# Twelve of the 28 down matmuls of each attention item move between the next item's scores and this item's values

## What was changed

Of the down matmuls behind each item's values, twelve are issued between the next item's scores and this item's values. The number issued up to the end of the loop (300) and in all (352) is the same. The count `done`, by which VectorE places its residual adds, is taken over the same order.

```diff
-FILL = [24, 0, 28, 28, 28, 28, 28, 28, 48, 60]
+FILL = [24, 0, 16, 16, 16, 16, 16, 16, 36, 48]
+
+AHEAD = [12] * NI
...
                 for k in range(NI):
                     if k + 1 < NI:
                         scores(s, k + 1)
+                    fill(AHEAD[k])
                     values(s, k)
...
                 for k in range(NI):
-                    done = sum(FILL[:2 + k])
+                    done = sum(FILL[:2 + k]) + sum(AHEAD[:k + 1])
```

## The computation

```python
def layer(x, ...):
    u = rms_norm(x, attn_norm_g) @ w_in
    q, k, v, cb, cc, cx, mq = split(u)
    a  = window_attention(rms_norm(q), rms_norm(k), v, sinks)   # 8 heads of 64, window of whole chunks
    cy = cb * causal_conv(cc * cx, conv_w)                      # 3 taps
    mo = memory_attention(rms_norm(mq), mem_k, mem_v)           # 4 heads, 256 memory tokens
    mix = concat([rms_norm(a), rms_norm(cy), rms_norm(mo)])
    h = x + mix @ w_out
    gate, up = split(rms_norm(h, ffn_norm_g) @ w_gate_up)       # 2816 each
    return h + (silu(gate) * up) @ w_down
```

## Baseline

| | before |
|---|---|
| time, median of 3 runs | 3205.68 us (3102.6 to 3232.76) |
| the profiled execution | 3101.72 us, span 3100.2 us |
| granted clock, all cores | 0.991 to 0.992 |
| TensorE busy with matmuls | 3018.8 us, 97% |
| VectorE, ScalarE, GpSimd busy | 48%, 45%, 16% |
| TensorE share of the chain that ended last | 95% |
| down matmuls (L522) | 5632, 21% of the chain |

### One profiled run, no edit

The page is one execution under the profiler, slowest core; times in us unless marked ns, Lnnn a source line. Parts: engine busy times, 40 slices in busy tenths (PEclk is TensorE's granted clock), DMA queues, the critical chain, the costliest instruction groups (busy, mean ns, idle before and its releaser), DMA issues.

```text
span 3100.2 us, 64994 instructions; the slowest of 8 cores (3097.6 to 3100.2 us)
## 1 busy us (share of the span) xinstructions
PE 3018.8 (97%) x24578; PEld 2318.6 (75%) x24640; DVE 1473.7 (48%) x2558; ACT 1391.1 (45%) x2072; POOL 495.7 (16%) x908
## 2 busy tenths in 40 slices
PE   5799999999999999999999999999999999999999
PEld 3477777777777777777877777777777777777777
DVE  5635536265362644626355362543626446263431
ACT  5626446164451645426364362645516354362520
POOL 1111212111121211211111121111212111121111
PEclk9799999999999999999999999999999999999999
DMA  9586968879697795979979788796977969788786
GB/s 191 83 134 105 160 109 140 128 115 156 103 146 122 122 153 98 152 129 166 167 129 163 114 138 130 112 145 102 148 122 124 141 100 148 115 130 141 123 139 119
DMA packets 163308, 407.57 MB, mean 131 GB/s; under 512 B 48192, under 2 KB 56768, under 8 KB 163008
## 3 DMA queue, kind: packets, MB, share of 16 engines
q0 software_dynamic: 142464, 378.59, 78.1%
q1 hardware_dynamic: 20544, 24.82, 2.8%
HBM read 768.73 MB, written 14.20 MB: 253 GB/s over the span
## 4 chain that ended last, share of the span: by engine, by line
PE 95%; ACT 2%; issue 1%; DVE 1%; DMA 0%; ACTq 0%; SPq 0%; DVEq 0%
PE ps L337 66%; PE ps L522 21%; PE ps L347 2%; PE ps L506 2%; PE ps L378 1%; PE ps L435 1%; ACT pT L773 1%; PE ps L496 1%; PE ps L461 1%; ACT L773 0%; PE ps L479 0%; DVE mx L926 0%; DMA x<-xT 0%; PE ps L395 0%; DVE xa L926 0%
## 5 line engine op out<-in xcount | busy, mean ns | idle before, releaser
L337 PE MATMUL ps<-mx,w 128*128 128x288 bf16 x13312 | 1648.4, 287 | 8.0 <-DVE mx L926 3.8
L337 PEld LDWEIGHTS ps<-mx,w 128*128 128x128 bf16 x13312 | 1302.9, 98 | 347.1 <-issue 15.8
L1318 DVE TENSOR_TENSOR act<-ps,rs 128x576 bf16<-128x576 f32 x352 | 266.7, 758 | 979.0 <-PE ps L337 953.2
L522 PE MATMUL ps<-act,w 128*128 128x288 bf16 x5632 | 714.8, 286 | 0.0
L872 ACT ACTIVATE rs<-ps 128x576 f32<-128x576 f32 x352 | 228.8, 650 | 1077.0 <-PE ps L337 1076.8
L522 PEld LDWEIGHTS ps<-act,w 128*128 128x128 bf16 x5632 | 548.8, 98 | 159.6 <-issue 5.8
L1370 POOL DMA_DIRECT2D w<-WA x536 | 285.1, 533 | 1720.3 <-PE ps L337 1344.8
L337 PE MATMUL ps<-xa,w 128*128 128x288 bf16 x3328 | 428.5, 287 | 1.0 <-DVE xa L926 1.0
L337 PEld LDWEIGHTS ps<-xa,w 128*128 128x128 bf16 x3328 | 324.6, 98 | 86.7 <-issue 2.4
L1370 POOL DMA_DIRECT2D w<-WD x256 | 135.3, 529 | 860.3 <-PE ps L337 433.8
L773 ACT ACTIVATE pT<-ps 128x1024 bf16<-128x1024 f32 (+1 forms) x192 | 182.3, 1001 | 32.2 <-PE ps L435 30.6
(11 more groups left out here) (127 smaller groups left out, 1784.0 us busy)
## 6 DMA issues: line engine op xcount, KB each, us to landing
w<-WA POOLq DMA_DIRECT2D x536, 512.0 KB, 8.6
w<-WD POOLq DMA_DIRECT2D x256, 352.0 KB, 5.2
x<-xT SPq DMA_DIRECT2D x16, 576.0 KB, 12.1
yT<-x SPq DMA_DIRECT2D x15, 576.0 KB, 7.6
mkcTs<-mkcT POOLq DMA_DIRECT2D x16, 128.0 KB, 11.0
vall<-mvc POOLq DMA_DIRECT2D x64, 32.0 KB, 10.3
x<-memT SPq DMA_DIRECT2D x4, 256.0 KB, 10.5
o_mk<-den SPq DMA_DIRECT2D x8, 128.0 KB, 11.6
```

The costliest lines, as they stand in the source:

```text
L337: m = e.matmul(ps[u][:, 512 * b:512 * b + H], wv[:, kc, co:co + 128], src[:, kc, H * si:H * si + H], start=kc == 0, stop=kc == 7)
L522: m = e.matmul(ps[0][:, 512 * si:512 * si + H], wv[:, k % 11, :], act[:, k, H * si:H * si + H], start=k == 0, stop=k == NJ - 1)
L1318: e.tensor_tensor(out=halves(act[:, j, :]), in0=u2(UPS[j % 2][1]), in1=halves(rs[rs_slot.get((s, "silu", j), 0)][:]), op=ALU.mult).then_in ...
```

## Timing with the edit

The kernel needs nearly the same time, 0.33% more.

The change makes the kernel slightly slower: the ratio of the changed kernel to the kernel before is 1.0033, with a 95% interval of 1.0022 to 1.0045. Compared from here on are only runs in which neither die is over 1% slower than the other at a lower granted clock, and medians are theirs; two of the three runs of the kernel before that the table ahead of the prediction covers took over 3% longer than the third and are not among them. The changed kernel takes 3112.06 to 3113.33 us, median 3113.05, where the kernel before takes 3102.24 to 3102.94 us, median 3102.6. That is 10.5 us more, or 0.70 us for each of the 15 steps that carry a down product through their attention.

What follows compares the result with a forecast made beforehand. TensorE, busy 97% of the span, was taken to bound the kernel. 6 us won and 2 us lost made 4 us less than 3102.6, so 3098 us, range 3088 to 3225, with 0.95 for within 2%.

Steps and rivals of the forecast that it cites:

- TensorE sets the time: Whole kernel: TensorE is busy 97% of the span; moving matmuls adds no work, so only its waits can change.
- 0.4 us a step to be won at the first item's values: TensorE's wait before the first item's values, about 0.4 us, is covered by twelve matmuls: 15 steps, 6 us won.
- the bank of the conv sums: Before the first item's values: the 0.4 us wait was put down to this bank, freed by the logarithm ending at 2327.50.
- 0 to 0.3 us a step, 2 us in all, to be lost at the sums behind the seventh item: Behind the seventh item (m1): squares slip by up to 0.9 us, VectorE's folds to about 2363.5; some 2 us lost.
- Elsewhere nothing is held up: At the other items: ScalarE comes to values just after they end in their new place, so scores are not held up.
- The strongest way to the other side: VectorE's in-order residual adds hold folds back a full microsecond more, next scores too: 2 us x 15, about 3130 us.

## Review

### Why the prediction was wrong

The prediction was 3098 us, 4 us under the kernel before; measured were 3113.05 against 3102.6 us, 10.5 us over it. So the direction was wrong, and that the range of 3088 to 3225 us holds the result is no merit of its working: the upper end came from the spread of the kernel before.

The main cause of the 10.5 us is one residual add in VectorE's order. TensorE writes the down product in half products of 22 matmuls, in turn into two PSUM halves, and VectorE empties each by adding it to the residual. The first half product is finished at its 22nd matmul, but VectorE adds it only after the denominators of the first attention item, which need that item's values. The third half product, from the 45th matmul on, writes the same PSUM half. Before, twenty matmuls (2.45 us at 0.1225 us) stood between the values and that point, and the denominators and the add fitted in. VectorE of the kernel before:

```profile
2328.66 1.39 DVE L1116 TENSOR_TENSOR den<-ps,esink 64x512 f32<-64x512 f32 x2 [1.39 <-PE ps L506]
2330.08 0.46 DVE L1156 TENSOR_TENSOR x<-ps,x 128x288 f32<-128x288 f32 x1
```

Now eight stand there (0.98 us), and TensorE waits in each of 15 steps. With the add put ahead of the denominators and nothing else touched, the changed kernel fell from 3113.05 to 3099.23 us. With the add where the change left it and 20 instead of 12 matmuls ahead of those values, the kernel took 3128.56 us, and the recorded wait went from 11.5 to 26.2 us.

- **TensorE sets the time, so the change can only win or make a wait of it.** Right. No work was added: with the first and the seventh item as before, twelve matmuls ahead of the values of the other six and one add placed later, the kernel took 3102.16 us, against 3102.41 of the kernel before in the same measurement.
- **0.4 us a step to be won at the first item's values.** Right in place and size. With the add moved ahead of the denominators, the first item took 4.94 us from scores to scores in place of the 5.38 of before, so 0.44 us a step or 6.6 us. That the wait was for the bank of the conv sums, freed by their logarithm, was only argued; the profile names no releaser there ("issue"), and no run isolated it.
- **0 to 0.3 us a step, 2 us in all, to be lost at the sums behind the seventh item, because ScalarE's squares and with them VectorE's folds (its additions of two blocks of squares) come later.** The mechanism was right, the size somewhat low: the two sums take 0.76 us in place of 0.52, 0.24 us a step or 3.6 us. With the first item alone as before, the kernel took 3106.11 us, 3.7 us over before. The squares slipped as forecast: they end 0.56 us before the first sum is due (2370.81 against 2371.37), before the change 1.46 us (2361.91 against 2363.37), so 0.90 us later. The second fold then starts about 0.18 us behind them (2370.99, an estimate from its end at 2371.74 and the 0.75 us that one fold takes). VectorE's own order was nearly as late: its folds follow one another 0.67 us apart (1.42 us for the two before), so without the slip of the squares the second could have started at about 2370.83. No run separated the two.
- **Elsewhere nothing is held up, since ScalarE comes to an item's values just after they end.** This is the step that failed: it put every other wait at nothing. It looked at the banks of the scores and of the values, and at ScalarE, but never at the PSUM halves that the moved matmuls themselves write, nor at when VectorE empties them. The traces give this term as 0.89 us a step (the first item took 5.83 us, and 4.94 with the add moved ahead), 13.4 us in 15 steps; the times give 13.8 us (3113.05 to 3099.23). The trace of before held what was needed: the first add ran from 2330.08 to 2330.54, and the 45th matmul came about 20 x 0.1225 us behind the end of the values, near 2331.2. The slack was about 0.7 us and the change brought the deadline 1.47 us nearer (12 x 0.1225), so about 0.8 us of wait was to be read off beforehand; 0.89 were measured.
- **The strongest way to the other side: VectorE's in-order queue of residual adds holds back the folds and the next scores, 2 us a step, 3130 us.** The right engine and operation, at the wrong place. It was named without being followed to the one add that TensorE waits for.

Sum of what the traces show: 0.44 won, 0.89 and 0.24 lost, 0.69 us a step, 10.4 us in 15 steps; predicted were 6 us won and 2 us lost in the 15.

One expectation of an experiment fell in the same way. It, too, overlooked where VectorE's queue puts an add. With the first and the seventh item as before and only the other six changed, 3102 to 3103.5 us were expected and 3116.7 were measured: VectorE stood 1.45 us waiting to add a half product whose PSUM half TensorE did not need yet, and the sums came late. Placing that add behind the next item's copy brought 3102.16 us. The Trainium skill, page "PSUM — Partial Sum Buffer", section "Engine vs sequencer instructions", says "ScalarE/VectorE/GpSimdE queues are strict FIFO". The traces here agree: in the changed kernel VectorE idled for 2.43 us in front of the denominators, although a finished half product stood behind them.

### What to carry to other kernels

When matmuls are moved, check the buffers that they write themselves, with the slack of each as the trace has it (end of the operation that frees the buffer against the first matmul that needs it), not only the buffers of their new neighbours. In an in-order queue that serves two streams, an operation that is ready goes ahead of one that waits for the bottleneck engine, and one that is not urgent goes behind it: here, moving single adds of 0.46 us was worth 13.8 us (3113.05 to 3099.23) and 14.5 us (3116.7 to 3102.16). Where a rule places such operations by a count, a new spacing needs the rule worked out anew at every item.

### What the runs showed of the hardware

Breaking the down product at six more places in a step, by issuing twelve of its matmuls ahead of the values of six items, cost nothing that can be measured: 3102.16 against 3102.41 us. The number of changes between 64-row weights (scores) and 128-row weights did not grow by it, so what such a change costs is not shown. The idle time printed before a matmul understates a stall: 0.72 us was printed where the stretch grew by 0.89 us against the kernel with the add moved ahead. A late start inside a group does not show as idle time at all; the second sum's 0.24 us appears only as a group of four matmuls that lasts 0.93 us in place of 0.65.
